# A sequence-mixing block on 8 cores: the own chunk on both partition halves, weight buffers opened earlier, and the last two channel tiles made half by half

## Chip, cores and metric

One Trainium2 chip, all 8 of its cores, one program on each. The metric is the device time in microseconds of the slowest core. Lower is better.

## What is computed

One layer of a hybrid encoder block on x of 512 tokens by 1024 features, in float32:

```python
h = rms_norm(x, norm_mix_w)
qa, ka, va, z, xbc, dt_raw, qs, ks, vs, gate_logits = split_cols(h @ w_in)
oa = swa_sink_attention(qa, ka, va, sinks, rel_bias)        # window of 128 keys
ob = ssd_mixer(z, xbc, dt_raw, conv_w, conv_b, ...)         # conv of 4 taps, silu, chunks of 64, state 128
oc = stick_breaking_attention(qs, ks, vs)
merged = g0 * (oa @ wo_a) + g1 * (ob @ wo_b) + g2 * (oc @ wo_c)     # g = sigmoid(gate_logits)
x = x + merged @ w_merge
f = relu(rms_norm(x, norm_ffn_w) @ w_ff1) ** 2              # 4096 features
out = rms_norm(x + f @ w_ff2, final_norm_w)
```

In `ssd_mixer` a chunk of 64 tokens has a part of its own, y_diag = (C B^T * decay * dt) x over 16 heads in two groups, and a part from all tokens before it.

## The kernel before

**Who does what.** Each core makes the output of its own 64 tokens. Keys, values and the SSD channels are made for a window of 512 tokens that ends with the own chunk; everything else is made for the 64 own tokens alone. All weights are streamed by every core: 75 pieces of 128 x 2048 float32 (1 MiB each), in the order in which `plan()` numbers them.

**The order of work.** `plan()` writes one list, STEPS, by hand. Each engine (TensorE, VectorE, ScalarE, GpSimd) walks this same list and issues its own share of each step, in that order; semaphores join them. Steps that multiply weights are counted in `pe_done`: they are numbered from 0 below. A `tile` step of the window is 24 matmuls of 512 columns (8 blocks of features, each with a high and a low part of the weights: `split` makes them on ScalarE, L646, and VectorE, L804, from the raw piece). An `own` step multiplies half of a tile's pieces by the 64 own tokens. `drain` takes a tile's bank away; of a channel tile `xs` it is `tok` (L876, VectorE, which frees the bank), the first tap (L632, ScalarE) and three taps (L783, VectorE), and `silu` (L723, ScalarE) ends it. `x_turn k` transposes the k-th finished channel tile on TensorE (L1322) and VectorE then writes `xw` and `xo` from it (L902, L904). `y_products k` (TensorE, L1331 and L1335) waits for `xw` of its two tiles. There are two banks for these tiles, `pj0` and `pj1`.

**The end of the window.** Before the change the window tiles end with step 35, `xs7`. Between and after them lie gate `gb`, and the output projections `uc` (step 24, 25) and `ua` (36, 37). Then come `y_products 3`, the sum `y_sum 1`, the norm `y_norm`, its transpose `y_turn` (L1343), and the products with `ub`, `merge`, `ff1` and `ff2`, steps 38 to 61. L1374 is the last matmul, of the final norm.

**How weights are fed.** The SyncE queue issues all loads, one after the other in order of the pieces (`load_piece`, L494). Ahead of each it waits until the buffer that the piece goes to is free. `RAW_AT` lists the buffers with the moment from which each may be filled at first, and `buffers()` gives each piece the buffer that is free soonest. Before the change, pieces 43 to 49 go to `window` buffers: places of the window's activations hH and hL and of `w_hi`, free once step 35 is done. Piece 43 is the first of the feed-forward weights. Pieces 43 to 74 are 32 pieces. Behind piece FINAL_ROWS_AFTER (36 before) the queue waits for two early semaphores, and loads `x_own` (L530) and the final norm's weights `wrow` (L531), 128 KB each, four loads in all.

```python
for n in range(12, len(PIECES)):
    load_piece(n)
    if n == FINAL_ROWS_AFTER:
        sy.wait_ge(sb_scored, 2)
        sy.wait_ge(swa_scored, 1)
        for half in range(2):
            ...
            sy.dma_start(x_own[r, :], ...)
            sy.dma_start(wrow[r, :], ...)
```

Of the kernel before, what the change touches and what calls it, by code (L numbers as in the profile page):

```python
# [63 lines left out]
def plan():  # L64
# [43 lines left out]
    def gate(name):  # L108
# [1344 lines left out]
```

## Time and profile before

| what | value |
|---|---|
| median of 2 runs | 323.05 us (313.57 and 332.53) |
| the profiled execution | 314.26 us |
| its span on the slowest core (core 4) | 312.1 us, cores 303.9 to 312.1 |
| busy on core 4 | TensorE 270.7 us, VectorE 124.4, ScalarE 84.3, GpSimd 19.0 |
| read from HBM | 81.76 MB, 263 GB/s over the span |

The span runs from the first to the last instruction of a core; the profiled execution's time lies 2.2 us above the longest span. All sums here are made against the profiled execution.

### The profile page before, as it was taken

The page shows a single profiled execution, that of the slowest core. Times are in us where ns is not written, and L with a number is a line of the kernel's source. Part 1 is how long each engine was busy: PE and PEld are TensorE (multiplying, and loading weights), DVE is VectorE, ACT ScalarE, POOL GpSimd, SP SyncE. Part 2 cuts the span into 40 slices and gives each one's busy share as a digit, 9 for nine tenths or more (in the row PEclk, how much of TensorE's full clock was granted, in tenths as well). Part 3 has the DMA queues.
Part 4 walks back from the last instruction along what each step waited for, and adds up shares of the span by engine and source line. Part 5 has one row for each costly group of instructions (what it writes and reads, how often), then busy time and mean ns, then how long its engine had stood idle before and what let it go on. Part 6 is the DMA issues. An engine that isn't in the chain of part 4 may idle for free.

```text
span 312.1 us, 3555 instructions; the slowest of 8 cores (303.9 to 312.1 us)
## 1 busy us (share of the span) xinstructions
PE 270.7 (87%) x1439; PEld 161.8 (52%) x1439; DVE 124.4 (40%) x212; ACT 84.3 (27%) x119; POOL 19.0 (6%) x46
## 2 busy tenths in 40 slices
PE   0687999999998999999989999955999999976762
PEld 0475845666663857668846778723653333311210
DVE  1797044075166363447786646652210200000002
ACT  2564331141646463633412322210010000000001
POOL 1001166000000030000000000001000000000000
PEclk9998999999997999999999999996999999999997
DMA  7999917994699944499998823099999999999961
GB/s 131 312 354 331 340 42 201 287 322 168 193 320 323 335 158 154 141 285 338 343 302 297 295 88 135 27 303 317 341 336 359 333 347 347 348 350 340 318 245 34
DMA packets 13103, 82.24 MB, mean 264 GB/s; under 512 B 1528, under 2 KB 2336, under 8 KB 3744
## 3 DMA queue, kind: packets, MB, share of 16 engines
q1 hardware_dynamic: 13008, 81.90, 79.8%
q8 instruction: 11, 0.18, 0.3%
q10 hardware_dynamic: 80, 0.13, 0.1%
q14 instruction: 4, 0.03, 0.0%
HBM read 81.76 MB, written 0.27 MB: 263 GB/s over the span
## 4 chain that ended last, share of the span: by engine, by line
PE 46%; issue 32%; DVE 10%; DMA 6%; ACT 4%; POOL 1%; SPq 1%; POOLq 0%; ACTq 0%
PE pj L1125 21%; PE pj L1113 10%; DMA raw<-weights 6%; PE pj L1188 4%; DVE w_lo L804 3%; DVE xsT L783 1%; PE mx L1263 1%; DVE squares L820 1%; PE mx L1331 1%; PE pj L1136 1%; PE mx L1322 1%; PE mx L1268 1%; POOL stat L585 1%; ACT w_hi L646 1%; DVE tok L876 1%
## 5 line engine op out<-in xcount | busy, mean ns | idle before, releaser
L1125 PE MATMUL pj<-hH,w_hi 128*128 128x512 f32 x112 | 45.1, 403 | 1.4 <-DVE tok L876 1.4
L1125 PE MATMUL pj<-hH,w_lo 128*128 128x512 f32 x112 | 43.7, 391 | 0.0
L1125 PE MATMUL pj<-hL,w_hi 128*128 128x512 f32 x112 | 43.7, 390 | 0.0
L1113 PE MATMUL pj<-raw,hown 128*64 128x512 f32 x160 | 38.2, 621 | 0.0
L1113 PE MATMUL mx<-raw,fT 128*64 128x512 f32 x128 | 30.1, 600 | 8.9 <-DMA raw<-weights 7.4
L804 DVE TENSOR_TENSOR w_lo<-raw,w_hi 128x1024 fp32r<-128x1024 f32 x22 | 26.1, 1223 | 15.0 <-ACT w_hi L646 14.9
L1113 PE MATMUL pj<-raw,h2T 128*64 128x512 f32 x128 | 29.1, 596 | 2.5 <-DMA raw<-weights 2.0
L783 DVE SCALAR_TENSOR_TENSOR xsT<-tok,cols,xsT 128x509 f32<-128x509 f32 (+2 forms) x30 | 22.5, 750 | 10.2 <-ACT xsT L632 9.5
L1125 PEld LDWEIGHTS pj<-hH,w_hi 128*128 128x128 f32 x112 | 21.0, 188 | 9.9 <-issue 3.6
L646 ACT ACTIVATE w_hi<-raw 128x1024 fp32r<-128x1024 f32 x22 | 22.1, 1050 | 7.6 <-DMA raw<-weights 6.3
L1125 PEld LDWEIGHTS pj<-hH,w_lo 128*128 128x128 f32 x112 | 21.0, 188 | 4.6
L1188 PE MATMUL pj<-w_hi,hH 128*128 128x512 f32 x32 | 11.8, 452 | 13.2 <-ACT w_hi L646 10.8
L1125 PEld LDWEIGHTS pj<-hL,w_hi 128*128 128x128 f32 x112 | 21.1, 188 | 4.0
L1113 PEld LDWEIGHTS mx<-raw,fT 128*64 128x64 f32 x128 | 8.6, 136 | 27.5 <-issue 18.3
L1113 PEld LDWEIGHTS pj<-raw,hown 128*64 128x64 f32 x160 | 11.0, 141 | 21.0 <-issue 20.8
L1113 PEld LDWEIGHTS pj<-raw,h2T 128*64 128x64 f32 x128 | 9.0, 137 | 20.1 <-issue 17.8
L632 ACT ACTIVATE xsT<-tok,cols 128x512 f32<-128x512 f32 x10 | 8.1, 814 | 31.4 <-DVE tok L876 31.4
L757 ACT ACTIVATE fT<-mx 128x512 f32<-128x512 f32 x4 | 2.4, 597 | 52.0 <-PE mx L1370 52.0
L885 DVE TENSOR_SCALAR fr<-pj 128x512 f32<-128x512 f32 x4 | 2.8, 692 | 34.2 <-PE pj L1113 34.2
L1188 PEld LDWEIGHTS pj<-w_hi,hH 128*128 128x128 f32 x32 | 6.5, 217 | 14.9 <-issue 10.8
L876 DVE TENSOR_TENSOR tok<-pj,rrow 128x512 f32<-128x512 f32 x10 | 6.9, 690 | 11.7 <-PE pj L1125 11.6
L1188 PE MATMUL pj<-w_hi,hL 128*128 128x512 f32 x32 | 11.1, 430 | 0.0
(244 smaller groups left out, 308.6 us busy)
## 6 DMA issues: line engine op xcount, KB each, us to landing
raw<-weights SPq DMA_DIRECT2D x73, 1024.0 KB, 16.8
xin<-x_window SPq DMA_DIRECT2D x4, 512.0 KB, 10.6
raw<-weights SPq DMA_DIRECT2D x4, 512.0 KB, 9.8
trev<-rel_rows SPq DMA_DIRECT2D x2, 128.0 KB, 12.5
x_own<-x_own SPq DMA_DIRECT2D x2, 128.0 KB, 13.9
wrow<-final_norm_w SPq DMA_DIRECT2D x2, 128.0 KB, 13.8
wdt<-w_dt SPq DMA_DIRECT2D x1, 128.0 KB, 18.8
out<-yout SPq DMA_DIRECT2D x1, 128.0 KB, 2.4
```

What stands on the lines that cost most here:

```text
L585: i = g.tensor_tensor(o, o, minus_half[:, :].broadcast_to([P, 2]) if last else minus_half[:, :], ALU.pow)
L632: a.activation(dst, src, ACT.Identity, scale=vec[:, col:col + 1], bias=vec[:, V_CB + ct:V_CB + ct + 1]).then_inc(signal, 1)
L646: a.activation(w_hi[h][:, cols], raw[s][:, cols], ACT.Copy).then_inc(weights_hi, 1)
L783: m = v.scalar_tensor_tensor(out=dst[:, d0 - t0:t1 - t0], in0=src[:, d0 - sh:t1 - sh], scalar=vec[:, col:col + 1], in1=dst[:, d0 - t0:t1 - ...
L804: v.tensor_tensor(w_lo[s][:, c], raw[s][:, c], w_hi[HI_SLOTS[k][0]][:, c].bitcast(F32), ALU.subtract).then_inc(lo_vec, 1)
L820: own(v.tensor_tensor(squares[:, 0:n, :], squares[:, 0:n, :], squares[:, n:2 * n, :], ALU.add))
L876: v.tensor_tensor(tok[ci % 2][:, :], BANKS[b], rrow[:, :], ALU.mult).then_inc(bank_read[b], 1)
L1113: m = pe.matmul(dst[OWN * h:OWN * h + OWN, 0:cols.stop - cols.start], tokens(k), w, start=begins, stop=ends)
L1125: m = pe.matmul(dst, w[:, kk, cols], h[:, kk, :], start=kk == 0 and x == 0, stop=kk == KT - 1 and x == 2)
L1136: m = pe.matmul(dst, h[:, kk, T - P:T], w[:, kk, :], start=kk == 0 and x == 0, stop=kk == KT - 1 and x == 2)
L1188: m = pe.matmul(BANKS[BANK[c]], h[:, 4 * q + kk, P * t:P * t + P], w[:, kk, :], start=q == 0 and x == 0 and kk == 0, stop=q == 1 and x == ...
L1263: m = pe.matmul(o, neg_tri[:, :], sp[k][:, 256 * j:256 * j + 256], start=False, stop=j == TT - 1, skip_group_check=True)
```

## The change

- **Own chunk on both halves.** The decay matrix `Md`, `dtri`, `dD`, `cbm`, `xo` of the own chunk lay on partitions 64 to 127 with 16 heads along the row. Now group 0 lies on partitions 64 to 127 and group 1 on 0 to 63, with 8 heads along the row. A copy of `tri` (`tri2`), and copies of the own dt values, are made for it. The spread matmuls of `espread` go to the two halves of one bank.
- **Early homes.** New buffers: two at 96 and 104 KiB (`dt`: free after the dt product), one at 157.5 (`pv`), and one at 48 (`split`: the second `w_hi`, free after the step that last reads it, 31). Of the window buffers, those at 64 and 80 become `window_half`: free after step 33. `tok`, `x_own`, `wrow` and `fr` move.
- **Where x_own and wrow go.** They now lie on `Md` and `dtri`, and their loads stand behind piece 42 (`FINAL_ROWS_AFTER` is the last piece of `merge`), after a wait for `y_product` 4, that is, for `y_products 3`.
- **The order.** At the start `x_square 2` and `x_square 3` move behind the drains of `v0` and `v1`. The piece of `xbc` is loaded and split ahead of gate `gc`; `ka_turn` and `sb_max 1` move behind the second half of `gc`. `gb` goes where `uc` was; `uc` and `ua` come after all window tiles. `cb` comes a tile earlier.
- **The last two channel tiles together.** xs6 and xs7 are made in four `x_half` steps (32 to 35) of 12 matmuls: features 0 to 511 of xs6, the same of xs7, then the upper halves of each. Then come: uc part 0 (36), x_turn 6, y_sum 0, y_products 2, uc part 1 (37), x_turn 7, ua part 0 (38), y_products 3, y_sum 1, ua part 1 (39). The later steps keep their order, with numbers two higher.

Not shown below: the places of `dtri`, `dD`, `xo`, `Md`, the copies in `decay`, and ScalarE's exp over all partitions.

```diff
@@ -114,8 +114,8 @@
     then(("x_make", 0), ("split", 0), ("x_square", 0), ("x_make", 1), ("v_half", (v[0], 0)), ("x_square", 1),
-         ("v_half", (v[1], 0)), ("split", 1), ("x_make", 2), ("x_square", 2), ("v_half", (v[0], 1)), ("x_sum", 0),
-         ("drain", v[0]), ("x_make", 3), ("x_square", 3), ("v_half", (v[1], 1)), ("x_sum", 1), ("drain", v[1]),
+         ("v_half", (v[1], 0)), ("split", 1), ("x_make", 2), ("v_half", (v[0], 1)), ("x_sum", 0), ("drain", v[0]),
+         ("x_square", 2), ("x_make", 3), ("v_half", (v[1], 1)), ("x_sum", 1), ("drain", v[1]), ("x_square", 3),
          ("v_half", (v[2], 0)), ("v_half", (v[2], 1)), ("x_sum", 2), ("drain", v[2]), ("v_half", (v[3], 0)),
@@ -124,19 +124,19 @@
     drain(qq)
+    kava_p = piece("w_in", 0, KT, C_KA, 256)
+    kava = tile("kava", 0, [kava_p])
     put(k01[1], ("q_turn", 0), ("dt_turn", 0))
     own(z, 0)
-    kava_p = piece("w_in", 0, KT, C_KA, 256)
-    kava = tile("kava", 0, [kava_p])
+    b_p, b = context("xbc", C_XBC + D, (0, 1))
     gc = gate("gc")
...
     put(k23[1], ("sb_max", 0), first=[("drain", z)])
-    b_p, b = context("xbc", C_XBC + D, (0, 1))
     own(gc, 0, ("split", b_p), ("sb_scores", 1))
-    put(kava, ("sb_sum", 0), ("ka_turn", 0), ("decay", 0), ("sb_max", 1))
+    put(kava, ("sb_sum", 0), ("decay", 0))
     ga = gate("ga")
-    own(gc, 1, ("sb_cum", 0))
+    own(gc, 1, ("sb_max", 1), ("ka_turn", 0), ("sb_cum", 0))
     drain(gc, ("sb_sum", 1))
@@ -146,29 +146,29 @@
     own(ga, 1)
+    gb = gate("gb")
     put(c, ("swa_turn", 0), first=[("drain", ga), ("split", x_p[0])])
+    x_p[2], (xs[4], xs[5]) = context("xs", C_XBC + 512, (4, 5))
+    own(gb, 0, ("swa_pv", 0), ("c_turn", 0), ("c_silu", 0))
+    put(xs[0], ("silu", 2), ("cb", 0), first=[("split", x_p[2])])
+    put(xs[1], ("silu", 3), ("x_turn", 0))
+    x_p[1], (xs[2], xs[3]) = context("xs", C_XBC + 256, (2, 3))
+    own(gb, 1)
+    put(xs[4], ("silu", 4), ("x_turn", 1), first=[("drain", gb), ("split", x_p[1])])
+    put(xs[5], ("silu", 5), ("x_turn", 2))
+    x_p[3], (xs[6], xs[7]) = context("xs", C_XBC + 768, (6, 7))
     uc = tile("uc", 0, rows("w_out", W_ROW["uc"], 0, (0, 1)))
-    own(uc, 0, ("swa_pv", 0))
-    own(uc, 1, ("c_turn", 0), ("c_silu", 0))
-    x_p[2], (xs[4], xs[5]) = context("xs", C_XBC + 512, (4, 5))
-    put(xs[0], ("silu", 2), first=[("drain", uc), ("split", x_p[2])])
-    gb = gate("gb")
-    put(xs[1], ("cb", 0), ("silu", 3), ("x_turn", 0))
-    x_p[1], (xs[2], xs[3]) = context("xs", C_XBC + 256, (2, 3))
-    put(xs[4], ("silu", 4), ("x_turn", 1), first=[("split", x_p[1])])
-    own(gb, 0)
-    put(xs[5], ("silu", 5), ("x_turn", 2))
-    own(gb, 1)
-    drain(gb)
-    x_p[3], (xs[6], xs[7]) = context("xs", C_XBC + 768, (6, 7))
+    ua = tile("ua", 0, rows("w_out", W_ROW["ua"], 0, (0, 1)))
     put(xs[2], ("silu", 6), ("x_turn", 3), ("y_products", 0), first=[("split", x_p[3])])
-    put(xs[3], ("silu", 7), ("y_products", 1), ("x_turn", 4), ("y_sum", 0))
-    ua = tile("ua", 0, rows("w_out", W_ROW["ua"], 0, (0, 1)))
-    put(xs[6], ("silu", 8), ("x_turn", 5))
-    put(xs[7], ("silu", 9), first=[("x_turn", 6)])
-    own(ua, 0, ("y_products", 2))
-    own(ua, 1, ("x_turn", 7), ("y_products", 3), ("y_sum", 1))
-    drain(ua, ("y_norm", 0), ("y_turn", 0))
+    put(xs[3], ("silu", 7), ("y_products", 1), ("x_turn", 4))
+    then(("x_half", (xs[6], 0)), ("x_turn", 5), ("x_half", (xs[7], 0)), ("x_half", (xs[6], 1)), ("drain", xs[6]),
+         ("silu", 8), ("x_half", (xs[7], 1)), ("drain", xs[7]), ("silu", 9))
+    own(uc, 0, ("x_turn", 6), ("y_sum", 0), ("y_products", 2))
+    own(uc, 1, ("x_turn", 7))
+    own(ua, 0, ("y_products", 3), ("y_sum", 1))
+    own(ua, 1)
+    drain(uc, ("y_norm", 0), ("y_turn", 0))
+    drain(ua)
     used = rows("w_out", W_ROW["ub"], 0, (0, 1, 2, 3))
@@ -195,11 +195,11 @@
-    own(ff1[0], 1, ("r2", 0))
+    own(ff1[0], 1)
...
-    own(ff2[0], 0, ("f_turn", 1))
+    own(ff2[0], 0, ("f_turn", 1), ("r2", 0))
@@ -262,18 +262,20 @@
 BEFORE_SB = main_before(("sb_scores", 0))
-BEFORE_UC = main_before(("own", (tile_of("uc"), 0)))
-FREE_FROM = {"start": -1, "window": LAST_WINDOW,
+UC_BEGUN = main_before(("own", (tile_of("uc"), 0))) + 1
+B_MADE = main_before(("tile", tile_of("xbc", 0))) + 1
+SPLIT = [k for what, k in STEPS if what == "split"]
+FREE_FROM = {"start": -1, "window": LAST_WINDOW, "window_half": LAST_WINDOW - 2, "split": LAST_STEP[SPLIT[-2]], "dt": main_before(("dt", 0)) - 1,
              "scored": main_before(("sb_scores", 1)) - 1, "summed": main_before(("sb_cum", 1)) - 1,
              "attention": main_before(("sb_av", 1)) - 1, "bias": main_before(("swa_turn", 0)) - 1,
-             "state": main_before(("y_products", 3)) - 1}
+             "pv": main_before(("swa_pv", 0)) - 1, "state": main_before(("y_products", 3)) - 1}
 RAW_AT = [(0, "start", None), (8, "start", None), (16, "start", None), (24, "start", None), (32, "start", None),
           (56, "start", None), (128, "start", BEFORE_SB - 1), (136, "start", BEFORE_SB - 1),
-          (186, "start", BEFORE_UC - 1),
+          (186, "start", UC_BEGUN - 1), (96, "dt", B_MADE - 1), (104, "dt", B_MADE - 1),
           (112, "scored", None), (136, "summed", None), (120, "attention", None), (128, "attention", None),
-          (148, "bias", None),
-          (40, "window", None), (48, "window", None), (64, "window", None), (72, "window", None),
-          (80, "window", None), (88, "window", None), (104, "state", None)]
+          (148, "bias", None), (157.5, "pv", None),
+          (48, "split", None), (40, "window", None), (64, "window_half", None), (72, "window", None),
+          (80, "window_half", None), (88, "window", None), (104, "state", None)]
 HI_AT = [(40, "start", None), (48, "start", None)]
@@ -290,10 +292,10 @@
 
-FINAL_ROWS_AFTER = TILES[tile_of("ub")][2][1]
-SPLIT = [k for what, k in STEPS if what == "split"]
+FINAL_ROWS_AFTER = TILES[tile_of("merge")][2][3]
 SLOTS = buffers(RAW_AT, range(len(PIECES)))
 HI_SLOTS = buffers(HI_AT, SPLIT)
+assert HI_AT[HI_SLOTS[SPLIT[-2]][0]][0] == 48
 
@@ -331,9 +333,9 @@
         qabd = at("qabd", 148, [PAIRS, P])
-        tok = [at("tok%d" % i, a, [T]) for i, a in enumerate((162.25, 144))]
-        wrow = at("wrow", 158.25, [512])
-        x_own = at("x_own", 146, [512])
+        tok = [at("tok%d" % i, a, [T]) for i, a in enumerate((144, 146))]
+        wrow = at("wrow", 176, [512])
+        x_own = at("x_own", 174, [512])
         trev = at("trev", 150, [PAIRS, KEYS])
@@ -478,8 +483,9 @@
         def _(sy):
-            free_from = {"scored": (sb_scored, 2), "summed": (sb_summed, 2), "attention": (sb_product, 2),
-                         "bias": (swa_turned, 1), "window": (pe_done, LAST_WINDOW + 1), "state": (y_product, 4)}
+            free_from = {"dt": (dt_product, 1), "pv": (swa_product, 1), "scored": (sb_scored, 2), "summed": (sb_summed, 2), "attention": (sb_product, 2),
+                         "bias": (swa_turned, 1), "window": (pe_done, LAST_WINDOW + 1),
+                         "window_half": (pe_done, LAST_WINDOW - 1), "split": (pe_done, LAST_STEP[SPLIT[-2]] + 1), "state": (y_product, 4)}
 
@@ -487,6 +493,8 @@
                     sy.wait_ge(*free_from[RAW_AT[s][1]])
+                    if RAW_AT[s][1] == "dt":
+                        sy.wait_ge(own_copied, 1)
                 if n < 2:
@@ -523,8 +531,7 @@
                 if n == FINAL_ROWS_AFTER:
-                    sy.wait_ge(sb_scored, 2)
-                    sy.wait_ge(swa_scored, 1)
+                    sy.wait_ge(y_product, 4)
                     for half in range(2):
@@ -901,22 +909,20 @@
-                    v.tensor_copy(xo[64:128, P * ct:P * ct + P], mx[64:128, 4 + k % 2, 3 * P:4 * P]).then_inc(xw_made, 1)
+                    r, c0 = slice(64, 128) if ct < 4 else slice(0, 64), P * (ct % 4)
+                    v.tensor_copy(xo[r, c0:c0 + P], mx[64:128, 4 + k % 2, 3 * P:4 * P]).then_inc(xw_made, 1)
...
-                    o = cbm[64:128, :, :]
-                    own(v.tensor_tensor(o, cb[64:128, :, TT - 1, :],
-                                        tri[64:128, 64:128].unsqueeze(1).broadcast_to([64, 2, OWN]), ALU.mult))
+                    v.tensor_copy(cbm[64:128, :], cb[64:128, 0, TT - 1, :])
+                    own(v.tensor_copy(cbm[0:64, :], cb[64:128, 1, TT - 1, :]))
+                    own(v.tensor_tensor(cbm[:, :], cbm[:, :], tri2[:, :], ALU.mult))
...
-                    for g2 in range(2):
-                        m = Md[64:128, 8 * g2:8 * g2 + 8, :]
-                        own(v.tensor_tensor(m, m, cbm[64:128, g2, :].unsqueeze(1).broadcast_to([64, 8, OWN]), ALU.mult))
-                    m = Md[64:128, :, :]
-                    own(v.tensor_tensor(m, m, dtv[64:128, TT - 1, :].unsqueeze(2).broadcast_to([64, SSD_HEADS, OWN]),
-                                        ALU.mult))
+                    m = Md[:, :, :]
+                    own(v.tensor_tensor(m, m, cbm[:, :].unsqueeze(1).broadcast_to([P, 8, OWN]), ALU.mult))
+                    own(v.tensor_tensor(m, m, own_dtv[:, :].unsqueeze(2).broadcast_to([P, 8, OWN]), ALU.mult))
...
-                    v.tensor_tensor(m, m, dD[64:128, :, :], ALU.add).then_inc(cb_ready, 1)
+                    v.tensor_tensor(m, m, dD[:, :, :], ALU.add).then_inc(cb_ready, 1)
@@ -1010,6 +1020,7 @@
                     v.wait_ge(y_product, 2 * k + 2)
+                    v.wait_ge(pe_done, UC_BEGUN)
                     v.wait_ge(*tile_read("z"))
@@ -1114,10 +1125,10 @@
 
-            def window_product(dst, n, j):
+            def window_product(dst, n, j, k0=0, k1=KT):
                 hi, lo = shaped(w_hi[HI_SLOTS[n][0]], n), shaped(w_lo[SLOTS[n][0]], n)
                 cols = slice(P * j, P * j + P)
-                for kk in range(KT):
+                for kk in range(k0, k1):
                     if j == 0 and kk % 4 == 0:
@@ -1197,6 +1208,11 @@
                     m.then_inc(pe_done, 1)
+                elif kind == "x_half":
+                    c, q = k
+                    if q == 0:
+                        bank_free(c)
+                    window_product(BANKS[BANK[c]], TILES[c][2][0], TILES[c][1] % 2, 4 * q, 4 * q + 4).then_inc(pe_done, 1)
                 elif kind == "own":
@@ -1233,8 +1249,9 @@
                     for half in range(2):
-                        src = dtri[64:128, 8 * half:8 * half + 8, :].rearrange("p h q -> p (h q)")
-                        m = pe.matmul(mx[64:128, half, :], ones[64:128, 0:64], src, start=True, stop=True)
+                        r = slice(64 * half, 64 * half + 64)
+                        m = pe.matmul(mx[r, 0, :], ones[r, 0:OWN], dtri[r, :, :].rearrange("p h q -> p (h q)"),
+                                      start=True, stop=True)
                     m.then_inc(steps_spread, 1)
@@ -1332,9 +1349,9 @@
                         for g2 in range(2):
-                            m = pe.matmul(mx[64 * g2:64 * g2 + 64, 1 - k // 2, HD * h:HD * h + HD],
-                                          Md[64:128, 8 * g2 + h, :], xo[64:128, 512 * g2 + HD * h:512 * g2 + HD * h + HD],
-                                          start=True, stop=True)
+                            r = slice(64 - 64 * g2, 128 - 64 * g2)
+                            m = pe.matmul(mx[64 * g2:64 * g2 + 64, 1 - k // 2, HD * h:HD * h + HD], Md[r, h, :],
+                                          xo[r, HD * h:HD * h + HD], start=True, stop=True)
                     m.then_inc(y_product, 1)
```

## Rows read from the trace of the kernel before

**Rows 1.** The page, part 2: DMA engines' busy tenths and GB/s, 40 slices of 7.8 us.

```profile
DMA  7999917994699944499998823099999999999961
GB/s 131 312 354 331 340 42 201 287 322 168 193 320 323 335 158 154 141 285 338 343 302 297 295 88 135 27 303 317 341 336 359 333 347 347 348 350 340 318 245 34
```

**Rows 2.** Timeline of the SyncE queue on core 4: start, duration, issue.

```profile
150.54 0.54 SPq L530 DMA_DIRECT2D x_own<-x_own  x1
...
152.40 0.61 SPq L531 DMA_DIRECT2D wrow<-final_norm_w  x1
...
199.56 0.81 SPq L494 DMA_DIRECT2D raw<-weights  x2
```

**Rows 3.** Timelines of cores 4 and 1: issues of pieces 43 to 74, last matmul.

```profile
199.56 73.73 SPq L494 DMA_DIRECT2D raw<-weights  x32
307.13 0.38 PE L1374 MATMUL mx<-stat,both_halves 128*128 128x1 f32 x2 [1.61 <-ACT y_sq L761]
...
195.78 69.55 SPq L494 DMA_DIRECT2D raw<-weights  x32
299.65 0.38 PE L1374 MATMUL mx<-stat,both_halves 128*128 128x1 f32 x2 [1.61 <-ACT y_sq L761]
```

**Rows 4.** Waits of TensorE on core 4: sum, times, longest.

```profile
PE mx L1113 <- DMA raw<-weights: 7.4, 7, 1.7
PE mx L1343 <- DVE y L1020: 4.1, 1, 4.1
PE pj L1113 <- DMA raw<-weights: 2.0, 2, 1.4
...
PE mx L1163 <- ACT ka L688: 1.6, 1, 1.6
...
PE pj L1125 <- DVE tok L876: 1.4, 1, 1.4
PE pj L1188 <- ACT vs L685: 1.3, 1, 1.3
```

**Rows 5.** Stretches of 6 us, core 4: busy by engine, granted clock, DMA share, GB/s.

```profile
30.00:36.00 6.00, 6.00 (x25) 4.92 (x24) 1.08 (x5) 0.83 (x2) 1.33 (x3) 0.85 1.00 350
...
96.00:102.00 6.00, 6.00 (x20) 2.10 (x20) 3.83 (x8) 4.16 (x6) 0.42 (x1) 0.72 1.00 345
...
162.00:168.00 6.00, 4.87 (x21) 4.02 (x22) 4.19 (x7) 1.45 (x2) 0.00 (x0) 1.00 0.87 272
...
216.00:222.00 6.00, 6.00 (x42) 4.05 (x40) 0.85 (x2) 0.00 (x0) 0.00 (x0) 0.70 1.00 326
```

**Rows 6.** The chain that ended last, core 4, in order: start, duration, what.

```profile
194.03 5.50 PE pj L1125 x24
```

**Rows 7.** Timeline of TensorE on core 4, behind the last window tile.

```profile
199.90 1.94 PE L1113 MATMUL pj<-raw,oa 128*64 128x512 f32 x8
201.66 1.04 PE L1331 MATMUL mx<-xw,cb 128*64 128x128 f32 x16
...
205.70 0.66 PE L1322 MATMUL mx<-ident,xsT 128*128 128x128 f32 x4 [0.75 <-ACT xsT L723]
207.54 1.09 PE L1331 MATMUL mx<-xw,cb 128*64 128x128 f32 x16 [1.18 <-DVE xo L904]
208.56 0.45 PE L1335 MATMUL mx<-xo,Md 64*64 64x64 f32 x8
213.07 1.11 PE L1343 MATMUL mx<-ident,y 128*128 128x128 f32 x4 [4.06 <-DVE y L1020]
```

**Rows 8.** Timeline of VectorE on core 4: drain of xs7, `x_turn 7`.

```profile
201.03 0.69 DVE L876 TENSOR_TENSOR tok<-pj,rrow 128x512 f32<-128x512 f32 x1
202.67 2.32 DVE L783 SCALAR_TENSOR_TENSOR xsT<-tok,cols,xsT 128x509 f32<-128x509 f32 x3 [0.94 <-ACT xsT L632]
206.40 0.69 DVE L902 TENSOR_TENSOR xw<-mx,dtw 128x512 f32<-128x512 f32 x1 [1.41 <-PE mx L1322]
207.10 0.29 DVE L904 COPY xo<-mx 64x128 f32<-64x128 f32 x1
```

More of the change, by code:

```diff
@@ L216 @@
 PIECES, TILES, STEPS = plan()
-MAIN = [s for s in STEPS if s[0] in ("v_half", "tile", "own")]
+MAIN = [s for s in STEPS if s[0] in ("v_half", "x_half", "tile", "own")]
 def main_tile(step):
@@ L227, in pieces_of @@
     used = TILES[c][2]
-    if step[0] == "tile":
+    if step[0] in ("tile", "x_half"):
         return used
@@ L323, in build @@
         xw = [at("xw%d" % i, 100 + 2 * i, [TT, P]) for i in range(4)]
-        dtri = at("dtri", 100, [SSD_HEADS, OWN])
-        dD = at("dD", 104, [SSD_HEADS, OWN])
-        xo = at("xo", 108, [D])
+        dtri = at("dtri", 176, [8, OWN])
+        dD = at("dD", 110, [8, OWN])
+        xo = at("xo", 108, [512])
         ks = at("ks", 112, [PAIRS, T])
@@ L370, in build @@
         h2T = at("h2T", 170, [4, 2, OWN])
-        fr = [at("fr%d" % i, 172 + 2 * i, [512]) for i in range(2)]
+        fr = [at("fr%d" % i, 188 + 4 * i, [512]) for i in range(2)]
         fT = [at("fT%d" % i, 96 + 2 * i, [4, 2, OWN]) for i in range(4)]
@@ L389, in build @@
         stat = at("stat", 203.25, [32])
-        acum = at("acum", 203.375, [16])
+        acum = at("acum", 203.375, [8])
+        own_dta = at("own_dta", 203.40625, [8])
         minus_half = at("minus_half", 203.4375, [1])
@@ L393, in build @@
         rexq = at("rexq", 203.5625, [8])
+        own_dtv = at("own_dtv", 203.59375, [8])
+        tri2 = at("tri2", 203.625, [OWN])
         dta = at("dta", 204, [TT, 16])
@@ L570, in masks @@
                 sel(ctx_one[:, :], ALU.is_ge, 0.0, -1, 0, 63)
+                for half in range(2):
+                    r = slice(64 * half, 64 * half + 64)
+                    own(g.tensor_copy(tri2[r, :], tri[r, r]))
                 own(g.memset(flip[:, :], 0.0))
@@ L882, in _ @@
                             v.wait_ge(f_turned, i - 1)
-                        else:
-                            v.wait_ge(y_product, 4)
                         v.tensor_scalar(fr[i % 2][:, :], BANKS[b], 0.0, None, ALU.max).then_inc(bank_read[b], 1)
@@ L956, in _ @@
                     v.wait_ge(own_copied, 1)
-                    v.tensor_tensor(dtri[64:128, :, :], tri[64:128, 64:128].unsqueeze(1).broadcast_to([64, SSD_HEADS, OWN]),
-                                    dta[64:128, TT - 1, :].unsqueeze(2).broadcast_to([64, SSD_HEADS, OWN]), ALU.mult)
+                    for g2 in range(2):
+                        r, h = slice(64 - 64 * g2, 128 - 64 * g2), slice(8 * g2, 8 * g2 + 8)
+                        v.tensor_copy(own_dta[r, :], dta[64:128, TT - 1, h])
+                        own(v.tensor_copy(own_dtv[r, :], dtv[64:128, TT - 1, h]))
+                    v.tensor_tensor(dtri[:, :, :], tri2[:, :].unsqueeze(1).broadcast_to([P, 8, OWN]),
+                                    own_dta[:, :].unsqueeze(2).broadcast_to([P, 8, OWN]), ALU.mult)
                     v.wait_ge(decay_exp, 1)
-                    v.tensor_copy(acum[64:128, :], mx[64:128, 5, 48:64])
+                    v.tensor_copy(acum[64:128, :], mx[64:128, 5, 48:56])
+                    v.tensor_copy(acum[0:64, :], mx[64:128, 5, 56:64])
                     own(v.tensor_tensor(dtw[:, :, :], dtv[:, :, :], rexp[:, :, :], ALU.mult))
@@ L1235, in _ @@
                     for half in range(2):
-                        src = dtri[64:128, 8 * half:8 * half + 8, :].rearrange("p h q -> p (h q)")
-                        m = pe.matmul(mx[64:128, half, :], ones[64:128, 0:64], src, start=True, stop=True)
+                        r = slice(64 * half, 64 * half + 64)
+                        m = pe.matmul(mx[r, 0, :], ones[r, 0:OWN], dtri[r, :, :].rearrange("p h q -> p (h q)"),
+                                      start=True, stop=True)
                     m.then_inc(steps_spread, 1)
```

26 lines of the change are left out of this document (13 added, 13 removed).

## The prediction, made before the change was run

> **What bounds the kernel now.** I read the page's slices first: from slice 26 on (203 us) the 16 DMA engines are full to the end, at 303 to 359 GB/s, and just before they stand nearly idle (slices 23 to 25) [rows 1]. So the last third is a stream of weights, and what counts is when that stream starts. The reader should look next at who starts it: the SyncE queue issues piece 43 at 199.6 us [rows 2], the moment at which the last window tile (step 35) ends, because piece 43 needs a window buffer. From there to the last matmul it is 307.1 - 199.6 = 107.6 us on core 4. Core 1 started its stream 3.8 us earlier and ended 7.5 us earlier: 103.9 us [rows 3]. That comparison is my main tool: the end follows piece 43, not TensorE. TensorE is ahead of the stream until late; its waits for weights (7.4 + 2.0 us) are all behind 275 us, and before that its stalls are the norm of y (4.1 us) and some of 1.3 to 1.6 us [rows 4]. Those before step 35 do count, since they put off the start of the stream. A stall also costs more than its length: after that for `ka` the granted clock is 0.72 over 96 to 102 us, so 0.28 x 6 = 1.7 us more; after that for `vs` it is 0.85 over 30 to 36 us; after the stall for y it is 0.70 over 216 to 222 us. After the 1.4 us at `tok` it stayed 1.00 [rows 5]. The lower level is 1.2 GHz, half of 2.4.
>
> **The change, up to the end of the window.**
> - The start. `x_square 2` no longer stands ahead of the mean that frees v0's bank. The wait of 1.3 us for `vs` [rows 4] goes, and with it the low clock, 0.15 x 6 = 0.9 us [rows 5]. A new wait of about 0.8 us for v1's bank may come, as `x_square 2` and `x_make 3` are now ahead of its mean. I take a gain of 2.2; the bounds are 0.6 and 2.2.
> - `ka_turn` moved behind gc's second half, and the `xbc` piece split earlier: 1.6 [rows 4] + 1.7 (clock) = 3.3 us. ScalarE's copy of `ka` has gc's matmuls as cover (3.6 us); without that cover the 1.6 would return.
> - `uc` moved behind the window: its two halves are of ua's size, 199.90 to 201.66 = 1.76 us each [rows 7], so 3.5 us leave the stretch. Nothing is saved, they are done later.
> - The wait of 1.4 us for `tok` (of xs4, behind VectorE's `cb`) [rows 4] goes: `cb` is a tile earlier and shorter, and `gb` part 1 stands between. Cover: 3.6 us of gb.
> - New wait: `c_turn` follows `swa_pv` at once, where uc's half covered ScalarE's copy of oa. I take 0.5 us; bounds 0 and the 1.2 us that the nearest such wait (`xw` ahead of y_products) takes [rows 7].
> - Own chunk on two halves: VectorE, ScalarE and GpSimd rows get half as long, the two spread matmul pairs go to different halves. None is on the path once the `tok` wait is gone: 0, bounds -1 and +1.
> - The dt, pv and split buffers: pieces 14 to 42 come earlier. TensorE has no wait for weights before 275 us on this core [rows 4], so 0.
>
> Sum: 2.2 + 3.3 + 3.5 + 1.4 - 0.5 = 9.9. Step 35 ends at about 199.5 - 9.9 = 189.6 instead of 199.5.
>
> **The change, from the end of the window to piece 43.** By the buffers alone piece 43 could go after step 31 (some 176 us), 44 and 45 after step 33, 46 to 49 after step 35. But the SyncE queue is one list, and behind piece 42 it now waits for `y_product` 4 before x_own and wrow, which lie on `Md` and `dtri`; pieces 43 to 74 are queued behind that wait. Before, this wait was long fulfilled: x_own went out right behind its piece at 150.5 [rows 2]. So the start of the stream moves from the end of the window to the end of `y_products 3`. The Trainium skill ("DMA: Bandwidth & Descriptors", section "Anatomy of one DMA") says that a semaphore wait is done on the issuing sequencer before dispatch, which speaks against this change as placed; no sum here is taken from it.
>
> How long is it from the window's end to `y_products 3`? Let T be the end of x_half(xs6, 1); step 35 ends at T + 2.75 (half of 5.50 [rows 6]), so T is 186.8. VectorE is the chain. From `tok` to the end of the taps it takes 201.03 to 204.99 = 4.0 us [rows 8]. It does this for xs6 (T + 4.0), and then, as the list says, for xs7 (T + 8.0), and only then `xw` and `xo` of `x_turn 6`, 1.0 us [rows 8]: T + 9.0. `y_products 2` needs that `xw`. On TensorE, uc part 0 and the transposes of x_turn 6 are done at T + 5.4, so TensorE idles 3.6 us, with uc part 1 queued behind the waiting matmul. Then: y_products 1.4 (207.54 to 208.97), uc part 1 1.8, transposes 0.45, ua part 0 1.8, y_products 3 1.4 [rows 7]. That is T + 15.9 = 202.7. A stall of 3.6 us lies between those of 1.6 and 4.1 us that were followed by the low clock [rows 4, 5], so I add 1.7: 204.4. Before, `y_products 3` ended at 209.0 [rows 7].
>
> The four loads of x_own and wrow take 150.54 to 153.01 = 2.5 us of the queue [rows 2]. Piece 43: 206.9, against 199.6. The early homes from 43 on give nothing, and the stream starts 7.3 us later.
>
> **The end.** The last matmul follows piece 43 by 107.6 us on core 4 and 103.9 on core 1 [rows 3]; I take 105.7, since the cores will be closer together when the `ka` stall is gone. 206.9 + 105.7 = 312.6. From the last matmul to the span's end 312.1 - 307.1 = 5.0, and 2.2 from the span to the execution's time: 319.8, say 320. That is 1.8% above the profiled 314.26. The median of the two runs shown, 323.05, is their mean, and the profiled execution stands near the faster of them; my number is to be set against 314. TensorE, which starts `ub` some 7 us earlier than before, only waits longer for weights: those 9.4 us [rows 4] should become 20 to 25.
>
> By the Trainium skill ("HBM Reference", "Specifications") a core has about 358 GB/s when its neighbour streams too. An estimate by it: 33.55 MB of 32 pieces in 93.7 us. The full slices at the end show 340 to 350 [rows 1], but the stretch as a whole took 103.9 us and more, so the trace gives less; with that figure the end would be some 10 us earlier, at 310, within 2% of before.
>
> **Rivals.**
> - *The early homes act* (faster). If `y_products 3` were not what holds 43 back, or came by 190 us, the stream would start at 176 to 184 and TensorE would be the bound: ub at 208 instead of 215, and from there 307.1 - 215.0 less 9.4 of waits = 82.7 us, plus 5.0 and 2.2: 298. For it: the gap in slices 23 to 25 [rows 1] is what they aim at. Against it: the order of the queue. 0.07.
> - *The wait is there, but TensorE arrives without the stall or the low clock* (no change). If VectorE did x_turn 6 in time, `y_products 3` would end at T + 12.3 = 199.1, piece 43 at 201.6, and with 103.9 to 107.6 the time is 312.7 to 316.4: 315. For it: this chain is pieced together by me. Against: VectorE's list. 0.20.
> - *The front gains don't come* (slower, one mechanism). The gains at `vs` and `ka` (5.5 us) rest on stalls that may return one step on: the v1 bank instead of v0's, `ka_turn` behind `sb_max 1` on ScalarE. As piece 43 now hangs on TensorE's progress through `y_products 3`, each us lost is a us of the end. Price 5.5: 325. It decides from about 1 us of lost gain, as the forecast stands 1.8% up. 0.13.
>
> **How the numbers follow.** My forecast has 0.60: 320, from 316 (tail of core 1) to 324 (tail of core 4 and twice the low clock). The likeliest gives the number. For 8 in 10 the range is 311 to 327: it leaves out the first rival and the ends of the others. 2% is about what a measurement of this kernel can tell, and 2% up is 320.5, in the middle of my forecast: of its 0.60 about 0.32 lies over it. Slower 0.32 + 0.13 = 0.45; same 0.28 + 0.19 = 0.47; faster 0.08.
>
> **What would show it.** In the changed kernel's profile: no issue of weights between 176 us (piece 42) and 204 to 209 us, with the x_own loads first behind the gap, directly after `y_products 3`; a DMA share near 0 for some 20 us ahead of it; a wait of TensorE at L1331 on `xo` or `xw` of about 3.6 us, followed by a low clock; no wait at `ka`; step 35 at about 190 us; 104 to 108 us from piece 43 to the last matmul; waits for weights of 20 us or more. The prediction is wrong if piece 43 goes out before `y_products 3`, if TensorE's waits between 185 and 205 us are small, or if the tail from piece 43 is shorter than 100 us.

## The result and the profile after

The changed kernel takes 322.07 us (median of 11 runs, 320.64 to 348.07) against 313.93 us (10 runs, 312.65 to 332.53) for the kernel before. The ratio is 1.026, with a 95% interval of [1.023, 1.029]. So it is slower by 2.6%. The forecast was 320.0 us with the most weight on "within 2%". The number lies inside the range of 311 to 327, but the change falls on the other side of 2%. In some runs of either kernel the cores of one die show a lower granted clock and the time is 6 to 8% longer, as in one of the two runs behind the 323.05 shown before; every ratio here leaves such runs out.

The profiled execution took 322.33 us. Its spans are 317.1 to 320.6 us, core 0 the longest. First the page, part 2, of the kernel after (40 slices of 8.0 us):

```profile
PEclk9999999999999999999999996998888888888886
DMA  7999919997977368999970300189999999999951
GB/s 133 318 369 338 307 42 288 304 328 297 334 278 252 127 232 250 316 350 333 346 290 2 131 0 2 42 263 334 338 333 345 346 348 345 349 341 348 330 196 33
```

In [rows 1] the engines were nearly idle for three slices. Now slices 21 to 25 move 2, 131, 0, 2 and 42 GB/s: in slices 21 to 24, 32 us, one 1 MB piece comes and nothing else. The reason is in the SyncE queue. Its timeline on core 0 (start, duration, issue), and the row of its waits:

```profile
161.41 13.76 SPq L502 DMA_DIRECT2D raw<-weights  x2
204.65 0.52 SPq L537 DMA_DIRECT2D x_own<-x_own  x1
205.21 0.60 SPq L538 DMA_DIRECT2D wrow<-final_norm_w  x1
205.85 0.60 SPq L537 DMA_DIRECT2D x_own<-x_own  x1
206.49 0.60 SPq L538 DMA_DIRECT2D wrow<-final_norm_w  x1
207.12 72.45 SPq L502 DMA_DIRECT2D raw<-weights  x32
```

```profile
SPq L537 <- PE mx L1353: 29.5, 1, 29.5
```

The queue issues piece 42 at 174.9 us and then waits 29.5 us for L1353, the last product of `y_products 3`. The four small loads go out directly behind it, and piece 43 only then, at 207.1 us; in [rows 2] it went at 199.6, and `x_own` had gone at 150.5. The buffers that the change opened earlier for pieces 43 to 49 are free and stay empty until then.

Next TensorE on core 0 in this stretch, which answers to [rows 7]:

```profile
188.31 1.94 PE L1124 MATMUL pj<-raw,oc 128*64 128x512 f32 x8
190.38 0.66 PE L1339 MATMUL mx<-ident,xsT 128*128 128x128 f32 x4
194.57 1.97 PE L1348 MATMUL mx<-xw,cb 128*64 128x128 f32 x16 [3.54 <-DVE xo L913]
196.48 0.69 PE L1353 MATMUL mx<-xo,Md 64*64 64x64 f32 x8
197.10 3.68 PE L1124 MATMUL pj<-raw,oc 128*64 128x512 f32 x8
200.71 0.78 PE L1339 MATMUL mx<-ident,xsT 128*128 128x128 f32 x4
201.42 1.94 PE L1124 MATMUL pj<-raw,oa 128*64 128x512 f32 x8
203.18 1.04 PE L1348 MATMUL mx<-xw,cb 128*64 128x128 f32 x16
204.16 0.45 PE L1353 MATMUL mx<-xo,Md 64*64 64x64 f32 x8
```

The window ends at 188.3, against 199.9 in [rows 7]: that is over 11 us earlier, 3.5 of them because `uc` now comes later. Then TensorE waits 3.54 us for `xo`. The reader should compare the two halves of `uc`: the one ahead of the wait takes 1.94 us, the one behind it 3.68. The granted clock is 0.50 over 195 to 201 us, the lower level of 1.2 GHz, and the same work costs 1.7 us more at it. On the other cores the second half takes 3.1 to 3.7 us. VectorE, meanwhile, works off the drain of xs7 before `x_turn 6`:

```profile
185.70 0.69 DVE L886 TENSOR_TENSOR tok<-pj,rrow 128x512 f32<-128x512 f32 x1 [4.48 <-PE pj L1136]
...
189.58 0.68 DVE L886 TENSOR_TENSOR tok<-pj,rrow 128x512 f32<-128x512 f32 x1
191.20 2.32 DVE L793 SCALAR_TENSOR_TENSOR xsT<-tok,cols,xsT 128x509 f32<-128x509 f32 x3 [0.94 <-ACT xsT L642]
193.44 0.68 DVE L910 TENSOR_TENSOR xw<-mx,dtw 128x512 f32<-128x512 f32 x1
194.13 0.29 DVE L913 COPY xo<-mx 64x128 f32<-64x128 f32 x1
```

The end of the run on core 0, with the waits of TensorE on core 4, the core of [rows 4] (sum, times, longest):

```profile
315.62 0.43 PE L1391 MATMUL mx<-stat,both_halves 128*128 128x1 f32 x2 [1.60 <-ACT y_sq L771]
```

```profile
PE mx L1124 <- DMA raw<-weights: 12.7, 13, 1.7
...
PE pj L1124 <- DMA raw<-weights: 9.6, 8, 1.6
PE mx L1348 <- DVE xo L913: 3.5, 1, 3.5
...
PE pj L1199 <- ACT vs L695: 0.6, 1, 0.6
PE mx L1179 <- ACT oa L754: 0.6, 1, 0.6
```

From piece 43 to the last matmul it is 108.5 us. On core 4 the waits for weights went from 9.4 us [rows 4] to 22.3, those for `ka` and `tok` are gone, and that for `vs` fell from 1.3 to 0.6.

One table carries most of what follows. For all eight cores of one profile it gives the mean time of piece 43, the spread of those times (latest less earliest), the mean time of the last matmul, and the length, which is the mean time between the two. Chip A is that of experiments 1 to 4 and 7, chip B that of experiment 6, and experiment 5 ran on a third; that of the first two rows is not on record. It is read from the same two rows of each core's timeline as [rows 3].

| kernel (chip) | piece 43 | spread | last matmul | length |
|---|---|---|---|---|
| before | 197.7 | 5.7 | 303.2 | 105.5 |
| after | 206.0 | 2.3 | 314.0 | 108.0 |
| after (B) | 206.1 | 2.3 | 313.4 | 107.3 |
| after (A) | 206.1 | 2.4 | 315.1 | 109.0 |
| turn first (A), twice | 203.2, 202.8 | 2.2, 2.4 | 313.6, 312.0 | 110.4, 109.2 |
| wait without loads (A), twice | 203.4, 203.4 | 2.8, 3.1 | 313.6, 314.1 | 110.1, 110.8 |
| before with the wait (A), twice | 209.1, 207.3 | 8.0, 6.8 | 314.7, 313.6 | 105.5, 106.2 |
| whole tiles (B) | 202.4 | 1.3 | 309.6 | 107.2 |

### The profile page after: what moved, and what is told of

It is laid out like the page before. It is cut to its first block, busy times and chain, and to the rows that moved or that the text cites. A ratio compares the mean times of both kernels' runs of the same rounds, so it can differ in the third digit from the quotient of the medians.

```text
span 320.6 us, 3562 instructions; the slowest of 8 cores (317.1 to 320.6 us)
## 1 busy us (share of the span) xinstructions
PE 282.9 (88%) x1439; PEld 163.7 (51%) x1439; DVE 122.1 (38%) x218; ACT 83.9 (26%) x119; POOL 18.6 (6%) x48
## 4 chain that ended last, share of the span: by engine, by line
PE 54%; issue 35%; DVE 4%; DMA 3%; ACT 2%; POOL 1%; SPq 0%; POOLq 0%; DVEq 0%; ACTq 0%
PE pj L1136 23%; PE pj L1124 12%; PE pj L1199 6%; DMA raw<-weights 3%; PE pj L1147 2%; PE mx L1348 2%; DVE xsT L793 1%; PE mx L1272 1%; PE mx L1339 1%; PE mx L1280 1%; PE mx L1285 1%; PE mx L1298 1%; PE mx L1224 1%; PE mx L1353 1%; PE mx L1330 1%
## 5 line engine op out<-in xcount | busy, mean ns | idle before, releaser
L1124 PE MATMUL mx<-raw,fT 128*64 128x512 f32 x128 | 36.4, 707 | 6.9 <-DMA raw<-weights 6.2
L1124 PE MATMUL pj<-raw,h2T 128*64 128x512 f32 x128 | 35.2, 703 | 3.7 <-DMA raw<-weights 3.1
L1124 PE MATMUL pj<-raw,hown 128*64 128x512 f32 x160 | 36.5, 598 | 0.0
L1124 PEld LDWEIGHTS mx<-raw,fT 128*64 128x64 f32 x128 | 9.5, 154 | 30.2 <-issue 22.3
L1124 PEld LDWEIGHTS pj<-raw,h2T 128*64 128x64 f32 x128 | 10.2, 155 | 26.8 <-issue 23.6
```

Of the source, the lines that this page charges most:

```text
L1124: m = pe.matmul(dst[OWN * h:OWN * h + OWN, 0:cols.stop - cols.start], tokens(k), w, start=begins, stop=ends)
```

## Experiments

**1. Take the wait out of the weights' queue.** ScalarE issues the four loads behind the square of `y_norm`, where it has nothing else to do.

```diff
-                if n == FINAL_ROWS_AFTER:
-                    sy.wait_ge(y_product, 4)
-                    for half in range(2):
 (ScalarE, behind y_norm's square)
+                    a.wait_ge(y_product, 4)
+                    for half in range(2):  # the same four loads, a.dma_start
```

> The changed kernel with the four loads of x_own and wrow issued by ScalarE's queue, behind the square of y_norm and a wait for y_products 3; the SyncE queue has neither the loads nor the wait. Theory 1 (the wait holds the stream back): piece 43 goes out when step 31 is done, about 176 us, pieces 44 and 45 at 183, 46 to 49 at 188. The share of idle DMA ahead of it goes, TensorE becomes the bound from ub on: 209.7 + 82.7 + 5.0 + 2.2 = 300 us, ratio to before 0.955, and TensorE's waits for weights fall under 5 us. Theory 2 (the stream's length is what grew, because TensorE's clock and the stalls put it behind): removing the wait does little, 317 to 322 us, ratio above 1.01.

It took 299.39 us (298.88 to 300.01), ratio 0.951 [0.948, 0.954] to the kernel before. The page, the SyncE queue, and the waits of TensorE on core 2, its slowest:

```profile
GB/s 143 242 364 322 339 171 179 288 309 339 287 298 268 282 114 229 254 301 332 339 339 348 194 43 254 285 311 343 328 348 322 337 341 344 339 334 332 333 132 35
```

```profile
162.07 96.24 SPq L502 DMA_DIRECT2D raw<-weights  x34
```

```profile
PE mx L1347 <- DVE xo L912: 3.5, 1, 3.5
PE mx L1123 <- DMA raw<-weights: 3.1, 4, 1.1
```

The issues run on without the gap, the hole in the stream shrinks to two slices, and the waits for weights fall to 3.1 us. Piece 43 goes out at 175.4 us in the mean of the cores. The stall at `y_products 2` is unchanged, yet 22 us are gone. So the wait in the queue, and not the stall, is what makes this kernel slow. Experiment 4, which moves the same loads and keeps the wait, takes 323.62 us on the same chip.

**2. The same wait in the kernel before.** Nothing else of the change is made.

```diff
+                if n == 42:
+                    sy.wait_ge(y_product, 4)
```

> The kernel before with one line more: a wait for y_products 3 in the SyncE queue behind piece 42. Nothing else of the change. Theory 1: piece 43 goes out at 209 instead of 199.6 us on core 4, the end moves by the same 9.5 us: 323.4, ratio 1.03. If TensorE's waits for weights before (9.4 us) had slack to give, the end would move by less than 5 us, ratio under 1.015. The stream's length shows whether lateness alone makes it longer: 105.5 us in the mean of the cores if not, 108 if so.

326.51 us (324.27 to 340.79), ratio 1.035 [1.029, 1.040]. The wait alone makes the old order slower too, and by more than the whole change does, as it lacks the gains of the front: its piece 43 goes out at 209.1 us in the mean, and at 206.0 in the changed kernel. The table shows the second thing: with late but spread starts (6.8 to 8.0 us apart) the length is 105.5 and 106.2 us. In the kernel before it was 105.5, so lateness alone adds little.

**3. Shorten the way to `y_products 3`.** x_turn 6 goes ahead of the drain of xs7, so that VectorE makes its `xw` 4 us earlier.

```diff
-         ("silu", 8), ("x_half", (xs[7], 1)), ("drain", xs[7]), ("silu", 9))
-    own(uc, 0, ("x_turn", 6), ("y_sum", 0), ("y_products", 2))
+         ("silu", 8), ("x_half", (xs[7], 1)))
+    own(uc, 0, ("x_turn", 6), ("drain", xs[7]), ("silu", 9), ("y_sum", 0), ("y_products", 2))
```

> The changed kernel with x_turn 6 ahead of the drain of xs7 in the list, so that VectorE makes xw and xo of xs6 before the taps of xs7. The wait stays where it is. Theory 1 (the end hangs on y_products 3): the wait of 3.5 us at y_products 2 shrinks to about 1.1, the low clock behind it goes, a wait of some 1.5 us comes at x_turn 7; y_products 3 ends 1.2 us earlier, or 2.9 with the clock, and the time falls by as much, to 319 to 321. Theory 2 (the end hangs on the stream alone, whose length grows with what is in front): no change, 322.

320.93 us (320.13 to 322.52), ratio 1.019 [1.016, 1.023]. The stall of 3.5 us became two of 1.2 us, and piece 43 came some 3 us earlier. Against the 322.07 us of the kernel after the time fell by only 1.1 us, and the length is 110.4 us.

**4. Keep the wait, take the loads away.** The loads are issued as in 1, the wait stays behind piece 42.

```diff
                 if n == FINAL_ROWS_AFTER:
                     sy.wait_ge(y_product, 4)
-                    for half in range(2):  # the four loads, now on ScalarE as in 1
```

> The changed kernel with the SyncE queue's wait for y_products 3 behind piece 42 kept, and the four loads moved to ScalarE's queue. It takes 2.5 us of issues and 0.5 MB ahead of piece 43 away, and nothing else. If the stream's length of 108 us (105.5 in the mean of the cores before) is due to these loads' data ahead of it, it falls to about 106 and the time by 2.5 + 2 us, to 317.5. If it is due to the cores starting their streams together (within 2.3 us, against 5.7 before), it stays at 108, and the time falls by 2.5 us, to 319.5.

323.62 us (322.39 to 343.94), ratio 1.026 [1.023, 1.030]. Piece 43 goes out 2.6 us earlier and the time does not move: the 2.5 us of queue time that the prediction charged for these loads is real, but moving it to ScalarE gains nothing measurable here. The two results looked like a rule, that an earlier common start is given back by a longer stream. Experiment 7 tests it.

**5. The front alone.** The kernel before, with the start's order, the earlier `xbc` piece, and the moves of `ka_turn` and `sb_max 1`.

```diff
-    put(kava, ("sb_sum", 0), ("ka_turn", 0), ("decay", 0), ("sb_max", 1))
+    put(kava, ("sb_sum", 0), ("decay", 0))
-    own(gc, 1, ("sb_cum", 0))
+    own(gc, 1, ("sb_max", 1), ("ka_turn", 0), ("sb_cum", 0))
```

> The kernel before with the changed order of the first third alone: x_square 2 and 3 behind the drains of v0 and v1, the xbc piece ahead of gate gc, ka_turn and sb_max 1 behind gc's second half. My sum gave these 5.5 us up to the window's end on a core that has the ka stall, 2.2 on one that has not, so all cores issue piece 43 at about 194.3, within 2 us of each other. If the stream takes 105.5 us: last matmul at 299.8, time 307.0, ratio 0.977. If a common start makes it 108: 309.5, ratio 0.985. If the gains do not come: no change.

Ratio 0.986 [0.982, 0.989], from the runs of 310.08 and 310.88 us. So part of the change is worth 1.4% and is hidden in the whole. In its profile cores 4 and 5 have a mean granted clock of 0.89 and issue piece 43 over 10 us after the rest. On the other six it goes out at 192.5 to 194.2 us, 1.7 us apart, and the length is 105.8 to 108.6, mean 107.5. With a common start the stream is longer in a kernel without the wait too, and without any small loads beside it.

The kernels before and after, unchanged, on the chip of experiment 5:

> The kernel before, unchanged, profiled on the chip of the next three runs, so that the length of the stream (piece 43 to the last matmul) and its rate can be compared on one chip. Mean over the cores 105.5 us and 346 GB/s in the full stretch if it is as in its first profile. If chips differ, both move for all four runs.

> The changed kernel, unchanged, on the same chip as the kernel before. Ratio 1.026. The stream takes 108 us in the mean if the cores' common start is what makes it longer than the 105.5 of the kernel before; if the difference came from the chip, both kernels show the same length here.

1.001, and 323.15 us with ratio 1.025 [1.022, 1.028]. In the kernel before the spread of piece 43 was 8.2 us there, and the length 105.9. In the profile of the kernel after four cores had a mean granted clock of 0.84 to 0.90 and started some 20 us late, so it says nothing on common starts.

**6. Whole tiles.** The last two channel tiles one after the other, with x_turn 6 as in 3. `window_half` becomes `window`. First the kernel after on this chip, then this one, then this one with the loads on ScalarE as in 1.

```diff
-    then(("x_half", (xs[6], 0)), ("x_turn", 5), ("x_half", (xs[7], 0)), ("x_half", (xs[6], 1)), ("drain", xs[6]),
-         ("silu", 8), ("x_half", (xs[7], 1)), ("drain", xs[7]), ("silu", 9))
-    own(uc, 0, ("x_turn", 6), ("y_sum", 0), ("y_products", 2))
+    put(xs[6], ("silu", 8), ("x_turn", 5))
+    steps.append(("tile", xs[7]))
+    own(uc, 0, ("x_turn", 6), ("drain", xs[7]), ("silu", 9), ("y_sum", 0), ("y_products", 2))
```

> The changed kernel, unchanged, as the yardstick of this chip for the three that follow: ratio 1.026, the stream 108 us in the mean of the cores after piece 43, which goes out at 206.

> The changed kernel with xs6 and xs7 made as whole tiles one after the other, as in the kernel before, window_half buffers free with the others, and x_turn 6 ahead of xs7's drain. The wait in the SyncE queue stays. Theory 1 (the two tiles made together cost a stall because both drains come at once): no wait of 3.5 us at y_products 2, y_products 3 ends at about 199.5 instead of 203.5, piece 43 at 202, time 318, ratio 1.013. Theory 2 (what is gained before piece 43 is given back in the stream, as with x_turn 6 first, where 2.9 us gave 1.1): ratio 1.019.

> Whole tiles and the loads of x_own and wrow on ScalarE's queue. Pieces 45 to 49 can go only when xs7 is done (189) instead of at 183 and 189. If TensorE is the bound, y_products 3 at 199.5 gives 4 us over the first edit's 299.4: 295.5, ratio 0.94. If the five pieces that come later make TensorE wait, the stream is the bound: 298 to 300.

The kernel after: 321.91 us, 1.027 [1.022, 1.032]. Whole tiles: 318.78, 1.018 [1.012, 1.023]. With the loads on ScalarE: 305.86, 0.973 [0.964, 0.981]. The halves do not help while the wait stands, for the buffers that they open are not used. In the last kernel the bound of cores 4 and 5 is TensorE: in its profile neither has a wait for weights among its rows, while core 7 still waits 6.7 us for them. A stretch reads, first on core 5 and then on core 7 (busy PE, PEld, DVE, ACT, POOL; then granted clock, DMA share, GB/s):

```profile
250.00:290.00 40.00, 40.00 (x156) 12.62 (x154) 1.38 (x2) 1.20 (x2) 0.00 (x0) 0.81 0.96 334
```

```profile
250.00:290.00 40.00, 32.76 (x148) 10.10 (x144) 1.88 (x3) 1.20 (x2) 0.00 (x0) 1.00 0.90 306
```

Cores 4 and 5 had a granted clock of 0.81 from 210 us on and set the span (303.3 and 303.8 us; the other six 296.1 to 301.7).

**The fastest version: 1 and 3 together, with the half tiles.**

> Loads on ScalarE's queue and x_turn 6 first, again, on the chip of the whole tiles: 296.5 to 298.5. Against whole tiles it shows what making the two tiles together is worth once the wait is gone: 0 to 3 us for it if pieces 44 and 45 matter, 0 to 2 against it if TensorE's stalls of 1.2 us each decide.

298.94 us (296.38 to 306.04), ratio 0.951 [0.941, 0.960]; on the chip of experiment 5 it had taken 298.82 to 318.23 us, without a ratio:

> Both edits: x_own and wrow on ScalarE's queue with no wait in SyncE's, and x_turn 6 ahead of the drain of xs7. TensorE is the bound then, so theory 1 (a stall of TensorE counts in full once the stream is early) has the 1.2 us of the chain and the 1.7 us of the low clock come off: 296.5 us, ratio 0.942. Theory 2 (the stream is still the bound, now from its early pieces on): as with the first edit alone, 299 to 300, ratio 0.951.

It beats both kernels and is not to be told apart from experiment 1. Against whole tiles (0.973 [0.964, 0.981], same chip) the half tiles are worth something once nothing holds the queue. In five of the six runs of the whole tiles a pair of cores had a mean granted clock of 0.93 to 0.94. The one run of them in which all cores had 0.98 or more took 302.55 us, and the two such runs of the half tiles 296.38 and 298.44, so the half tiles gain 4 to 6 us.

**7. Is an earlier start given back?** Four kernels once more, all on chip A.

> The kernel after, unchanged, on the chip of the three runs beside it. Theory A (a common start lengthens the stream): 107.5 to 108.5 us from piece 43 to the last matmul here, and some 110 in the two kernels that start it earlier. Rival B (the earlier kernels had a chip with a lower stream rate): this one has the same length as those two.

> x_turn 6 ahead of the drain of xs7, again. Theory A: length 1.5 to 2.5 us above that of the kernel after, time no more than 1.5 us below it. Rival B: the same length, time 2.5 to 3 us below it.

> Loads on ScalarE, wait kept in SyncE, again. Theory A: piece 43 some 2.5 us earlier than in the kernel after, length 2 us above it, the same time. Rival B: the same length, time 2.5 us lower.

> The kernel before with the wait for y_products 3 in SyncE behind piece 42, again. Theory A: start of the streams spread over 6 to 9 us, length 105 to 106, 2 us and more below that of the kernel after on this chip. Rival B: length within 1 us of the kernel after's.

The times that count are: the kernel after 323.51 us (one run), turn first 319.98 and 321.01 (ratio 1.013 [1.004, 1.023]), wait without loads 322.53 and 324.66 (1.023 [1.007, 1.039]), before with the wait 324.97 (one run). The table's rows for chip A hold their profiles. Turn first starts 3.3 us earlier than the kernel after, ends 3.1 us earlier in the mean and takes 2.5 to 3.5 us less. There the gain is kept, and the rule from experiments 3 and 4 falls for it. The 320.93 us of experiment 3 lie 2.6 us under this chip's 323.51 as well: the small gain there came from a comparison across chips. Without the loads the start is 2.7 us earlier and the end 1.0, with a length of 110.8 against 109.0. In that kernel ScalarE issues the small loads beside the first pieces, so all their data comes behind piece 43: 34.14 MB land from there to the last matmul. But in the kernel after it is 33.96 MB already. The 0.18 MB between them are worth 0.5 us at 340 GB/s, so 1.3 of the 1.8 us stay open. What stands in both tries is the spread: on one chip 109.0 with the starts 2.4 us apart, 106.2 with 6.8.

## Why the prediction was right, and where it was wrong

- **The wait in the queue** (piece 43 behind `y_products 3`): shown. The 29.5 us row, experiment 1 (7% faster without it) and experiment 2 (3.5% slower with it alone) agree. Piece 43 was forecast for 206.9 us and came at 207.1 on core 0, 206.0 in the mean.
- **The stall** of 3.6 us at `y_products 2`: measured 3.54, with VectorE's list as its cause; experiment 3 moved it. **The low clock** behind it: on core 0 it nearly doubled the first part of `y_products 2` (1.97 us against 1.04) as well as `uc`, 0.9 + 1.7 us, more than the 1.7 taken.
- **The front**: 9.9 us forecast, over 11 measured (188.3 instead of 189.6). The waits at `ka` and `tok` went and did not come back, `vs` still waits 0.6 to 0.7, `c_turn` 0.6 (0.5 taken). This lead of 1.3 us and the costlier low clock nearly cancelled, so it is in part luck that 204.4 fits `y_products 3`'s end of 204.6 so well.
- **The loads**: 2.5 us of the queue, 204.65 to 207.12. Right as queue time. Their data was put at nothing, though most of it lands behind the issue of piece 43 and so inside the next term. Experiment 4 shows that the 2.5 us can't be had back by moving the loads to ScalarE.
- **Waits for weights** of 20 to 25 us: 22.3 on core 4, but 9.3 on core 0. That core ran the stream at a granted clock of 0.81, so that its matmuls filled the time.
- **The step that failed is the term from piece 43 to the last matmul.** I took 105.7 us, below core 4's own 107.6, "since the cores will be closer together". It measured 107.0 to 108.5, mean 108.0, and 108.5 on the core that ended last. The sum then reads 207.1 + 108.5 + 5.0 + 1.7 = 322.3, where mine was 206.9 + 105.7 + 5.0 + 2.2 = 319.8. The sign of the argument was wrong: cores that start together take longer. Core 1 of the kernel before, which starts early, and core 0 of the kernel after, each in the first 10 us from piece 43:

```profile
195.80:205.80 10.00, 8.06 (x72) 4.35 (x70) 4.92 (x8) 1.44 (x2) 0.00 (x0) 0.93 0.90 351
```

```profile
207.10:217.10 10.00, 8.01 (x64) 5.65 (x66) 3.31 (x6) 0.38 (x1) 0.57 (x1) 0.94 0.85 257
```

351 GB/s against 257, small loads included. The three earliest cores of the kernel before get 329 to 357 and the four latest 224 to 242; in the kernel after every core gets 220 to 281. What matters is the neighbour. In the kernel before each of the pairs 0/1, 2/3, 4/5 and 6/7 has one early and one late core, 2 to 5 us apart. Core 0, with core 1 still loading and then with core 1 done, and core 1 in the second stretch:

```profile
280.00:290.00 10.00, 7.29 (x34) 2.34 (x32) 0.69 (x1) 0.60 (x1) 0.00 (x0) 1.00 1.02 350
296.00:300.00 4.00, 2.91 (x14) 0.63 (x12) 0.00 (x0) 0.00 (x0) 0.00 (x0) 1.00 1.01 426
```

```profile
296.00:300.00 4.00, 2.28 (x10) 0.78 (x10) 1.44 (x2) 0.72 (x2) 0.00 (x0) 1.00 0.00 0
```

Alone in its pair a core gets 426 GB/s instead of 350. It is the pair that counts and not the chip: over 296 to 298 us cores 0, 3 and 6, whose neighbours are done, get 422 to 426 GB/s, and cores 4 and 5, both still loading, 221 and 250. So a gap between the two starts gives the early core a stretch alone at the front, and the late core one at the end; with a common start neither has it. The pairs bear this out in five profiles in which no small loads lie near piece 43 (the kernel before and the kernel before with the wait, twice each, and the six cores of experiment 5). Five pairs that start 0.2 to 2.1 us apart have mean lengths of 106.4 to 108.1 us, mean 107.3. Thirteen that start more than 4 us apart have 104.6 to 106.8, mean 105.5; one pair lies between. That is 1.8 us of the 2.5 us by which the mean length grew from before to after. An estimate from the two rates gives less: 5 us alone are 0.38 MB more, or 1.1 us.

The second part is the data of the small loads. From piece 43 to the last matmul 33.63 MB land in the kernel before and 33.97 MB in the kernel after (mean of the cores); 0.34 MB take 1.0 us at 345 GB/s. This share is worked out, and no run tests it alone. The two parts make 2.8 us where 2.5 were measured, so neither is exact.

Core 4's own row would have given 206.9 + 107.6 + 7.2 = 321.7, which is 2.4% up. But it is the longest of the eight: the four late cores of that profile took 105.4, 105.7, 107.4 and 107.6 us, so taking it would have been right in part by luck. The prediction's side estimate of 93.7 us for the stream lies 12 us under its 105.7, so it leads to 308 and not to the stated 310.

What stays open: the length of the same kernel varies by chip and run (after: 107.3, 108.0, 109.0). On chip A its full stretches ran at 336 to 342 GB/s in the mean of the cores, on B at 342 to 348, and B has the shorter length. Turn first and wait without loads, both twice, have another 0.2 to 1.4 us over the kernel after on chip A that neither the spread nor the small loads explain.

## What to carry to other kernels

When a load is moved onto memory that comes free late, its wait stands in front of everything behind it in that queue; look at what is queued there, and put such a load on a queue whose next work comes after the wait anyway. A buffer opened earlier is worth nothing until the issuing queue can reach it. And where cores share the memory, a core's time from first load to end belongs to the pattern of starts in which it was measured. Compare the start with that of the neighbour in its pair, and take the length from pairs that start together when all are going to do so. Count the bytes of small loads that move next to the stream, and not only their place in the queue.

## What the runs showed of the hardware

- **A lower clock on two neighbouring cores.** In the kernel after, cores 0 and 1 had a granted clock of 0.81 and 0.79 over 230 to 270 us and the others 0.96 to 1.00; core 0 was busy in it for 38.0 us, core 4 for 30.2. Their spans hardly differ (320.6 and 318.8 against 317.1 to 320.2), as every core still waits for weights. In the last kernel of experiment 6, cores 4 and 5 had the same 0.81 and no wait for weights, and they were the slowest, by 1.6 us and more.
- **Two neighbouring cores share a rate.** In the kernel before, core 0 got 350 GB/s while core 1 loaded and 426 when core 1 had finished; cores 3 and 6 got 422 and 426 then.
- **A common start is slow.** In the kernel after, starting within 2.3 us of each other, the cores got 254 GB/s on average in the first 10 us (small loads included), 336 in the next and 343 to 347 up to 80 us. The six cores of experiment 5, with no small loads near, got 211 to 298 in their first 10 us, mean 250.
